# Prompt dilated attention: first head pair's values woven into half of the second pair's scores, copies of new rows in the tail stage

## The chip, the core and the metric

The kernel runs on one core of a Trainium2 chip. A core has five engines, each with an instruction queue of its own: TensorE (PE), VectorE (DVE), ScalarE (ACT), GpSimd (POOL) and SyncE (SP). SP and POOL issue nearly all DMAs here, through two queues that the same 16 DMA engines serve: SP's is the hardware queue (q1 in the profile), POOL's the software queue (q0). Engines wait for each other through semaphores that the kernel sets by hand. The metric is the device time of one execution in microseconds, as the median of several runs.

## What is computed

One inference step of a decoder layer, in float32: 1024 prompt rows and 8 x 8 sample rows of width 1024 are projected, run through two kinds of attention, mixed by gates, projected out, and run through a gated ConvFFN. Besides the results the step returns the new key and value rows. The change touches the prompt's dilated attention and those new rows:

```
DILATED_GROUPS = ((128, 1), (512, 4), (2048, 16))
def dilated_block(q, q_idx, k, v, window, dilation):
    ...
    s = jnp.einsum('bqhd,bqjhd->bhqj', q, kg).astype(jnp.float32) * (HEAD_DIM ** -0.5)
    s = jnp.where(valid[None, None], s, -jnp.inf)
    lse = jax.nn.logsumexp(s, axis=-1)
    p = jnp.exp(s - lse[..., None])
    o = jnp.einsum('bhqj,bqjhd->bqhd', p.astype(v.dtype), vg)
    return o, lse.transpose(0, 2, 1)

def dilated_mixture(q, groups):
    ...
    w = jax.nn.softmax(jnp.stack(lses, axis=0), axis=0)
    o = jnp.einsum('gbqh,gbqhd->bqhd', w.astype(outs[0].dtype), jnp.stack(outs, axis=0))
    ...
    kv_a = jnp.stack([ka, va], axis=3)
    new_kva = [kv_a[:, S - min(w, S):, g] for g, (w, _) in enumerate(DILATED_GROUPS)]
    new_kvb = jnp.stack([kb, vb], axis=2)
```

The outputs of the three groups are mixed by a softmax over their log-sums, so a head's values can be weighted only when its log-sums of all three groups are known.

## The kernel before

The program is a row of stages, each closed by a barrier of all engines (L139 to L143): the front stage projects the rows and writes queries, keys and values to `zs` in DRAM and the gates to `gs`; `prompt_dilated_stage` (names `pd_...`) does the dilated attention of the prompt; `prompt_stick_stage` and `sample_stage` follow; `tail_stage` (`tl_...`) does both gated projections, the output projection and the ConvFFN.

**Dilated stage.** Four heads are treated as two pairs (hp = 0, 1). A pair has H = 24 units, one for each of three groups (g) and eight row tiles (t); a unit has one or two key tiles of 128 (`near`). Units are numbered n = 0 to 47, the second pair's from 24. For a unit, TensorE turns the rows (L726) and multiplies queries by keys (`scores`, L739); VectorE adds the mask and takes the maximum (L656), and makes the bias `nm` (L661); ScalarE takes the exponentials in place in `pr` with their sums `den` (L616), and after each group the logarithm (L620); VectorE makes the log-sum `lse` (`log_sums`, L665). The three groups order rows differently, so SP stores `lse` to DRAM (`ls`, L578) and, once all eight stores of the pair have landed, loads all sums back in each group's order (`every`, L583). VectorE and ScalarE then make the factors (`shares`, L671 to L686, with `powers`, L624, in its middle), VectorE multiplies the probabilities by them (`scale`, L696), TensorE turns these (`turn_probs`, L748), ScalarE moves them out of PSUM (`move_probs`, L603), and TensorE multiplies by the values (`values`, L768, L773 or L778 by group) into `obank`; VectorE reads it out (`read_out`, L701).

The order on each engine is written out by hand. All 48 units' scores come first, and only then, pair by pair, shares, scaling, turns and values. On TensorE scores run at most two units ahead of VectorE (four score banks, two to a unit); a turn and the values of the unit before alternate.

POOL loads keys and the third group's values (L559, L566), waits until all value rows have landed, and then issues `copy_new_rows` (L487): 14 DMAs from `zs` to the outputs, in rows of 256 floats (and of 512 for `pb` and `sb`), DRAM to DRAM. It waits for them itself; nothing else does.

**Tail stage.** SP loads two blocks of the projection weights (`raw`, rows of 1024 floats) and the attention outputs of all four pairs (`oT`, rows of 1088 floats), six DMAs at once, then the other two weight blocks as their buffer comes free, the first two gates (`gate`) and small tables. ScalarE and VectorE split each into a high and a low part (L1713, L1717; L1837, L1841); TensorE multiplies (L461); VectorE multiplies by the gates (L1979, L1980), two for each of eight blocks of channels, and SP loads each gate of the next block when the one before has been used (L1668), with blocks of `w_o` between (L1631). POOL has no instruction of its own in this stage.

Of the kernel before, what the change touches and what calls it, by code (L numbers as in the profile page):

```python
# [515 lines left out]

def prompt_dilated_stage(nc, K, a, o, zs, ls, oTd):


    with stage(nc, "pd") as s:  # L520
# [5 lines left out]
        H, N = len(UNITS), 2 * len(UNITS)  # L526
# [10 lines left out]
        v_in = [s.sem(f"v_in{i}") for i in range(2)]  # L537
# [4 lines left out]
        ls_stored, every_in = [s.sem(f"ls_stored{i}") for i in range(2)], [s.sem(f"every_in{i}") for i in range(2)]  # L542
        v_done, o_done, o_stored, copied = (s.sem(n) for n in ("v_done", "o_done", "o_stored", "copied"))
        LOADS = [(0, 0), (0, 1), (1, None), (2, None)]
        row_count = [16, 16, 64, 32]
        block = s.ctx.enter_context(nc.Block())
# [42 lines left out]
        @block.gpsimd  # L589
        def _(pool):  # L590
            load_rows(pool, krow, KA, k_in)
            load_values(pool, (2,), v_in[1])
            pool.wait_ge(v_in[1], 2 * 16)
            pool.wait_ge(v_in[0], 6 * 16)
            copy_new_rows(pool, o, zs, copied)

        @block.scalar
        def _(act):
# [23 lines left out]
            def powers(hp):  # L622
                act.wait_ge(tops_done, hp + 1)
                act.activation(every[:, hp], every[:, hp], ACT.Exp).then_inc(powers_done, 1)  # L624

            def move_probs(n):
                if n >= 3:
                    act.wait_ge(v_done, n - 2)
                wide = at[n % H + 1] - at[n % H]
                move(H + n, pT[:, n % 3, 0:wide], wide)  # L630

            for u in range(H + 1):
                if u < H:
                    move_rows(u)
                if u >= 1:
                    exps(u - 1)
            for n in range(H, N):
                exps(n)
            for hp in range(2):
                powers(hp)  # L640
                for u in range(H):
                    move_probs(hp * H + u)

        @block.vector
        def _(dve):
# [56 lines left out]

            for n in range(N):
                scores(n)
                if n % QT == 2 and n >= QT:
                    log_sums(n // QT // 3 if n // QT % 3 else n // QT // 3 - 1, (n // QT - 1) % 3)
            log_sums(1, 2)
            for hp in range(2):
                shares(hp)
                for u in range(H):  # L710
                    scale(hp * H + u)
                    if hp == 1 and u == 3:
                        read_out(0)
            read_out(1)

        @block.tensor
        def _(pe):
# [64 lines left out]
            for u in range(H + 1):  # L782
                if u < H:
                    turn_rows(u)
                if u >= 1:
                    scores(u - 1)
            for n in range(H, N):
                scores(n)
            for n in range(N + 1):
                if n < N:  # L790
                    turn_probs(n)
                if n >= 1:
                    values(n - 1)

# [758 lines left out]

def tail_stage(nc, K, a, o, gs, oTd):


    with stage(nc, "tl") as s:
# [43 lines left out]

        small_in, gain_in, gain_f_in = s.sem("small_in"), s.sem("gain_in"), s.sem("gain_f_in")
        wp_in, o_in, g_in = [s.sem(f"wp_in{i}") for i in range(2)], [s.sem(f"o_in{i}") for i in range(4)], [s.sem(f"g_in{i}") for i in range(2)]
# [16 lines left out]
        def _(sp):  # L1620
# [51 lines left out]
            for i in range(3):  # L1672
                n = 3 if i < 2 else 2
# [31 lines left out]
            for i in range(YS):  # L1705
                sp.wait_ge(y_stored[i], 16 * len(range(i, RT, YS)))
            sp.wait_ge(out_stored, 16)

        @block.scalar
# [420 lines left out]
def program(nc, a, o, scratch):  # L2130
    zs, gs, oTd = scratch["zs"], scratch["gs"], scratch["oTd"]
    with ExitStack() as ctx:
# [12 lines left out]
        with ExitStack() as c1:  # L2145
            s1 = Store(nc, c1, "h1")
            hT_hi, hT_lo = s1.sb("hi", [P, KD, ROWS], F32R), s1.sb("lo", [P, KD, ROWS], F32R)
            front_stage(nc, K, a, o, hT_hi, hT_lo, zs, gs, copied)
        prompt_dilated_stage(nc, K, a, o, zs, scratch["ls"], oTd)
        with ExitStack() as c1:  # L2150
# [4 lines left out]
            sample_stage(nc, K, G, a, zs, oTd)  # L2155
        tail_stage(nc, K, a, o, gs, oTd)
        with nc.Block() as block:
# [56 lines left out]
```

## Time and profile before

| | us |
|---|---|
| median of 3 runs | 2141.88 (2140.56 to 2144.12) |
| profiled execution, its own time | 2144.74 |
| its span, first to last instruction | 2143.1 |
| dilated stage | from 530 to 676 |
| tail stage | from 1131 to the end |

The page of the whole execution has TensorE busy for 1919.3 us (90%), VectorE 997.1 (47%), ScalarE 590.8 (28%), POOL 116.8 (5%). A busy time says how long instructions of an engine were under way, not that they set the pace; in the views by time, a line stands for one or more instructions in a row, with its start, its length and, in brackets, how long the engine stood idle ahead of it and what released it. Landing times run from a DMA's issue to its completion. The granted clock (PEclk) is a share of TensorE's full 2.4 GHz; 0.5 is its lower level of 1.2 GHz.

### The profile page before, as it was taken

The page shows a single profiled execution, that of the slowest core. Times are in us where ns is not written, and L with a number is a line of the kernel's source. Part 1 is how long each engine was busy: PE and PEld are TensorE (multiplying, and loading weights), DVE is VectorE, ACT ScalarE, POOL GpSimd, SP SyncE. Part 2 cuts the span into 40 slices and gives each one's busy share as a digit, 9 for nine tenths or more (in the row PEclk, how much of TensorE's full clock was granted, in tenths as well). Part 3 has the DMA queues.
Part 4 walks back from the last instruction along what each step waited for, and adds up shares of the span by engine and source line. Part 5 has one row for each costly group of instructions (what it writes and reads, how often), then busy time and mean ns, then how long its engine had stood idle before and what let it go on. Part 6 is the DMA issues. An engine that isn't in the chain of part 4 may idle for free. (4 is left out here: it accounts for less than half of the span.)

```text
span 2143.1 us, 31609 instructions
## 1 busy us (share of the span) xinstructions
PE 1919.3 (90%) x11654; PEld 1622.3 (76%) x11654; DVE 997.1 (47%) x1960; ACT 590.8 (28%) x977; POOL 116.8 (5%) x211
## 2 busy tenths in 40 slices
PE   5999999999777755888885999999999999999985
PEld 4777778998444433656555888999999999999984
DVE  4302441000353872555556635555456545554555
ACT  3311001111663762333322123321221122212212
POOL 1000000000200201223210000000000000000000
PEclk9999999999677976999998999999999999999997
DMA  8554444111833905799946601211111111101102
GB/s 314 225 211 164 170 159 156 53 42 53 210 88 111 318 1 192 273 342 340 343 173 218 232 20 30 60 50 39 29 59 39 47 31 59 39 26 52 39 20 91
DMA packets 134188, 274.17 MB, mean 128 GB/s; under 512 B 23545, under 2 KB 75146, under 8 KB 130186
## 3 DMA queue, kind: packets, MB, share of 16 engines
q1 hardware_dynamic: 112570, 153.93, 21.5%
q0 software_dynamic: 21520, 118.91, 15.6%
q8 instruction: 65, 1.06, 0.2%
q14 instruction: 33, 0.27, 0.0%
HBM read 243.37 MB, written 79.10 MB: 150 GB/s over the span
## 5 line engine op out<-in xcount | busy, mean ns | idle before, releaser
L1939 DVE TENSOR_TENSOR tl_x<-tl_x,tl_ps 128x512 f32<-128x512 f32 (+1 forms) x198 | 135.8, 687 | 209.0 <-PE tl_ps L2096 209.0
L461 PE MATMUL tl_ps<-tl_T_lo,tl_up_hi 128*128 128x364 f32 (+1 forms) x1032 | 227.8, 329 | 0.0
L461 PE MATMUL tl_ps<-tl_T_hi,tl_up_lo 128*128 128x364 f32 (+1 forms) x1032 | 227.8, 329 | 0.0
L461 PE MATMUL tl_ps<-tl_T_hi,tl_up_hi 128*128 128x364 f32 (+1 forms) x1032 | 227.7, 329 | 0.0
L461 PEld LDWEIGHTS tl_ps<-tl_T_hi,tl_up_hi 128*128 128x128 f32 x1032 | 179.2, 188 | 1.4
L461 PEld LDWEIGHTS tl_ps<-tl_T_hi,tl_up_lo 128*128 128x128 f32 x1032 | 179.0, 188 | 0.0
L461 PEld LDWEIGHTS tl_ps<-tl_T_lo,tl_up_hi 128*128 128x128 f32 x1032 | 179.0, 188 | 0.0
L432 PE MATMUL fr_ps<-fr_w_hi,h_hi 128*128 128x512 f32 (+1 forms) x432 | 172.6, 400 | 0.0
L432 PE MATMUL fr_ps<-fr_w_lo,h_hi 128*128 128x512 f32 (+1 forms) x432 | 171.8, 398 | 0.0
L432 PE MATMUL fr_ps<-fr_w_hi,h_lo 128*128 128x512 f32 (+1 forms) x432 | 171.7, 397 | 0.0
L2096 PE MATMUL tl_ps<-tl_dn_hi,tl_f_hi 128*128 128x512 f32 (+1 forms) x396 | 157.1, 397 | 14.3 <-DVE tl_f_lo L1931 9.4
L2096 PE MATMUL tl_ps<-tl_dn_lo,tl_f_hi 128*128 128x512 f32 (+1 forms) x396 | 156.6, 396 | 0.0
L2096 PE MATMUL tl_ps<-tl_dn_hi,tl_f_lo 128*128 128x512 f32 (+1 forms) x396 | 156.3, 395 | 0.0
L350 DVE TENSOR_TENSOR fr_w_lo<-fr_raw,fr_w_hi 128x4096 fp32r<-128x4096 f32 x9 | 39.8, 4424 | 196.9 <-ACT fr_w_hi L254 196.9
L1760 ACT ACTIVATE tl_c<-tl_ps,tl_cb,tl_cw 128x728 f32<-128x728 f32 x44 | 42.2, 959 | 258.8 <-PE tl_ps L461 250.9
L1773 ACT ACTIVATE tl_f_hi<-tl_c 128x1088 fp32r<-128x1088 f32 x22 | 24.5, 1114 | 298.6 <-DVE tl_c L1929 298.6
L2096 PEld LDWEIGHTS tl_ps<-tl_dn_hi,tl_f_hi 128*128 128x128 f32 (+1 forms) x396 | 73.4, 185 | 32.4 <-DVE tl_f_lo L1931 9.7
L432 PEld LDWEIGHTS fr_ps<-fr_w_hi,h_lo 128*128 128x128 f32 (+1 forms) x432 | 79.4, 184 | 22.0
L432 PEld LDWEIGHTS fr_ps<-fr_w_hi,h_hi 128*128 128x128 f32 (+1 forms) x432 | 79.5, 184 | 21.7
L432 PEld LDWEIGHTS fr_ps<-fr_w_lo,h_hi 128*128 128x128 f32 (+1 forms) x432 | 79.4, 184 | 21.6
L1150 DVE COPY sm_kt<-sm_tbank 128x512 f32<-128x512 f32 x96 | 63.2, 658 | 65.8 <-PE sm_tbank L1412 65.4
L656 DVE CUSTOM_DVE_ANT_0 pd_pr<-pd_sbank,pd_mask 128x128 f32<-128x128 f32 (+1 forms) x96 | 29.9, 349 | 125.7 <-PE pd_sbank L739 125.4
(268 smaller groups left out, 3324.3 us busy)
## 6 DMA issues: line engine op xcount, KB each, us to landing
out_s<-in_cache POOLq DMA_DIRECT2D x8, 4080.0 KB, 21.4
tl_raw<-in_w_up SPq DMA_DIRECT2D x44, 512.0 KB, 4.8
fr_raw<-in_w_in POOLq DMA_DIRECT2D x9, 2048.0 KB, 9.7
pg_pages<-in_pool SPq DMA_DIRECT2D x64, 256.0 KB, 4.6
pg_pages<-in_pool POOLq DMA_DIRECT2D x64, 256.0 KB, 4.7
sm_pages<-in_pool POOLq DMA_DIRECT2D x64, 256.0 KB, 4.9
sm_pages<-in_pool SPq DMA_DIRECT2D x64, 256.0 KB, 4.8
zs<-fr_zt SPq DMA_DIRECT2D x48, 256.0 KB, 2.7
```

The lines of the kernel that those rows point to most:

```text
L350: dve.tensor_tensor(w_lo[:, p % 2, :, :], raw[:, p % 2, :, :], w_hi[:, p % 2, :, :].bitcast(F32), ALU.subtract).then_inc(lo_done, 1)
L432: last = pe.matmul(zbank[t % 3][0:n, :], h[:, k, t * P:t * P + n], w[:, p % 2, k, :], start=(m == 0), stop=(m == 3 * KD - 1))
L461: last = pe.matmul(out[:, n * 512:n * 512 + b - a], lhs, rhs[:, a:b], start=(i == 0), stop=(i == len(pairs) - 1))
L656: dve.tensor_tensor_reduce(out=pr[:, hp, at[u] + h * wide:at[u] + h * wide + wide], in0=sbank[:, bank:bank + wide], in1=mask[:, m0:m0 + wi ...
L1150: eng.tensor_copy(dst, src).then_inc(moved[1], 1)
L1760: act.activation(pieces(c[:, k, 0:FRONT]), front(u), ACT.Identity, bias=cb[:, ds(j + k * FT, 1)], scale=cw[:, 2, ds(j + k * FT, 1)]).then_ ...
L1773: act.activation(f_hi[:, u, :], c[:, 1, :], ACT.Copy).then_inc(f_hi_done, 1)
L1939: dve.tensor_tensor(x, x, dps[0:n, k * 512:k * 512 + 512], ALU.add).then_inc(added, 1)
L2096: last = pe.matmul(dps[0:n, k * 512:k * 512 + 512], x, w[:, k * 512:k * 512 + 512], start=(q == 0), stop=(q == 5))
```

## The change

Two edits. On TensorE, VectorE and ScalarE the first pair's shares are taken ahead of score unit 36 (H + LAG, LAG = 12). From there each score unit of the second pair is followed by one unit of the first pair: its scaling on VectorE, its move on ScalarE, its turn and the values of the unit before on TensorE. The other 12 units of the first pair, and then the whole second pair, follow as before. And `copy_new_rows` leaves the dilated stage: its 14 DMAs are issued by POOL at the start of the tail stage, with no wait ahead of them.

```diff
--- before.py
+++ after.py
@@ -514,7 +514,7 @@
     return [((slice(64 * part, 64 * part + 64), slice(0, QT)), by_class[part])]
 
 
-def prompt_dilated_stage(nc, K, a, o, zs, ls, oTd):
+def prompt_dilated_stage(nc, K, a, zs, ls, oTd):
 
 
     with stage(nc, "pd") as s:
@@ -540,7 +540,8 @@
         lden_done, lse_done, chain, tops_done, powers_done, share_done = (s.sem(n) for n in (
             "lden_done", "lse_done", "chain", "tops_done", "powers_done", "share_done"))
         ls_stored, every_in = [s.sem(f"ls_stored{i}") for i in range(2)], [s.sem(f"every_in{i}") for i in range(2)]
-        v_done, o_done, o_stored, copied = (s.sem(n) for n in ("v_done", "o_done", "o_stored", "copied"))
+        v_done, o_done, o_stored = (s.sem(n) for n in ("v_done", "o_done", "o_stored"))
+        LAG = H // 2
         LOADS = [(0, 0), (0, 1), (1, None), (2, None)]
         row_count = [16, 16, 64, 32]
         block = s.ctx.enter_context(nc.Block())
@@ -590,9 +591,6 @@
         def _(pool):
             load_rows(pool, krow, KA, k_in)
             load_values(pool, (2,), v_in[1])
-            pool.wait_ge(v_in[1], 2 * 16)
-            pool.wait_ge(v_in[0], 6 * 16)
-            copy_new_rows(pool, o, zs, copied)
 
         @block.scalar
         def _(act):
@@ -634,12 +632,17 @@
                     move_rows(u)
                 if u >= 1:
                     exps(u - 1)
-            for n in range(H, N):
+            for n in range(H, H + LAG):
                 exps(n)
-            for hp in range(2):
-                powers(hp)
-                for u in range(H):
-                    move_probs(hp * H + u)
+            powers(0)
+            for n in range(H + LAG, N):
+                exps(n)
+                move_probs(n - H - LAG)
+            for u in range(H - LAG, H):
+                move_probs(u)
+            powers(1)
+            for u in range(H):
+                move_probs(H + u)
 
         @block.vector
         def _(dve):
@@ -701,16 +704,21 @@
                     dve.tensor_copy(oT[:, hp, i * 512:i * 512 + 512], obank[:, i * 512:i * 512 + 512]).then_inc(o_done, 1)
 
             for n in range(N):
+                if n == H + LAG:
+                    shares(0)
                 scores(n)
+                if n >= H + LAG:
+                    scale(n - H - LAG)
                 if n % QT == 2 and n >= QT:
                     log_sums(n // QT // 3 if n // QT % 3 else n // QT // 3 - 1, (n // QT - 1) % 3)
             log_sums(1, 2)
-            for hp in range(2):
-                shares(hp)
-                for u in range(H):
-                    scale(hp * H + u)
-                    if hp == 1 and u == 3:
-                        read_out(0)
+            for u in range(H - LAG, H):
+                scale(u)
+            shares(1)
+            for u in range(H):
+                scale(H + u)
+                if u == 3:
+                    read_out(0)
             read_out(1)
 
         @block.tensor
@@ -784,13 +792,14 @@
                     turn_rows(u)
                 if u >= 1:
                     scores(u - 1)
-            for n in range(H, N):
-                scores(n)
-            for n in range(N + 1):
+            for n in range(H, N + 2 + H + LAG):
                 if n < N:
-                    turn_probs(n)
-                if n >= 1:
-                    values(n - 1)
+                    scores(n)
+                u = n - H - LAG - 1
+                if 0 <= u < N:
+                    turn_probs(u)
+                if u >= 1:
+                    values(u - 1)
 
 
 def prompt_stick_stage(nc, K, G, a, zs, oTd, extra_pool):
@@ -1551,7 +1560,7 @@
             turn_out_shared(NB - 1)
 
 
-def tail_stage(nc, K, a, o, gs, oTd):
+def tail_stage(nc, K, a, o, zs, gs, oTd):
 
 
     with stage(nc, "tl") as s:
@@ -1599,7 +1608,7 @@
         tp = ps[:, 2048:4096]
         ups, dps = ps[:, 0:3072], ps[:, 3072:4096]
 
-        small_in, gain_in, gain_f_in = s.sem("small_in"), s.sem("gain_in"), s.sem("gain_f_in")
+        small_in, gain_in, gain_f_in, rows_copied = s.sem("small_in"), s.sem("gain_in"), s.sem("gain_f_in"), s.sem("rows_copied")
         wp_in, o_in, g_in = [s.sem(f"wp_in{i}") for i in range(2)], [s.sem(f"o_in{i}") for i in range(4)], [s.sem(f"g_in{i}") for i in range(2)]
         wp_hi_done, wp_lo_done, o_hi_done, o_lo_done, m_ready, gated, summed, m_hi_done, m_lo_done = (s.sem(n) for n in (
             "wp_hi_done", "wp_lo_done", "o_hi_done", "o_lo_done", "m_ready", "gated", "summed", "m_hi_done", "m_lo_done"))
@@ -1706,6 +1715,10 @@
                 sp.wait_ge(y_stored[i], 16 * len(range(i, RT, YS)))
             sp.wait_ge(out_stored, 16)
 
+        @block.gpsimd
+        def _(pool):
+            copy_new_rows(pool, o, zs, rows_copied)
+
         @block.scalar
         def _(act):
             def head_o(k):
@@ -2146,14 +2159,14 @@
             s1 = Store(nc, c1, "h1")
             hT_hi, hT_lo = s1.sb("hi", [P, KD, ROWS], F32R), s1.sb("lo", [P, KD, ROWS], F32R)
             front_stage(nc, K, a, o, hT_hi, hT_lo, zs, gs, copied)
-        prompt_dilated_stage(nc, K, a, o, zs, scratch["ls"], oTd)
+        prompt_dilated_stage(nc, K, a, zs, scratch["ls"], oTd)
         with ExitStack() as c1:
             s1 = Store(nc, c1, "pg")
             G = {"pages": [s1.sb("pages", [P, PAGES, 512])], "table": s1.sb("table", [1, NB * PAGES], I32), "table_in": s1.sem("table_in"),
                  "page_in": [[s1.sem(f"page_in{u}{g}") for g in range(4)] for u in range(SLOTS)]}
             prompt_stick_stage(nc, K, G, a, zs, oTd, lambda pool: copy_caches(pool, a, o, copied, (0, 1)))
             sample_stage(nc, K, G, a, zs, oTd)
-        tail_stage(nc, K, a, o, gs, oTd)
+        tail_stage(nc, K, a, o, zs, gs, oTd)
         with nc.Block() as block:
             @block.sync
             def _(sp):
```

VectorE at score unit 36, before:

```order
L661 TENSOR_SCALAR pd_nm<-pd_mx 128x2
L656 ISA pd_pr,pd_mx<-pd_sbank,pd_mask 128x128
L656 ISA pd_mx 128x1
...
L661 TENSOR_SCALAR pd_nm<-pd_mx 128x2
L656 ISA pd_pr,pd_mx<-pd_sbank,pd_mask 128x256
```

The same place now (the line numbers are those of the changed file: L659 and L664 are the score unit, L674 to L689 the shares, L699 the scaling):

```order
L664 TENSOR_SCALAR pd_nm<-pd_mx 128x2
L674 TENSOR_TENSOR pd_top<-pd_every 128x48
L676 TENSOR_TENSOR pd_top<-pd_top,pd_every 128x48
L678 TENSOR_TENSOR pd_every<-pd_every,pd_top 128x144
L680 TENSOR_TENSOR pd_total<-pd_every 128x48
...
L689 TENSOR_TENSOR pd_share<-pd_every,pd_least 128x16 x3
L659 ISA pd_pr,pd_mx<-pd_sbank,pd_mask 128x128
...
L664 TENSOR_SCALAR pd_nm<-pd_mx 128x2
L699 TENSOR_SCALAR pd_pr<-pd_pr,pd_share 128x128 x2
L659 ISA pd_pr,pd_mx<-pd_sbank,pd_mask 128x256
```

The shares, with their wait for `every`, stand ahead of unit 36, and a scaling stands behind each score unit from there on.

TensorE at the end of the second pair's scores, before:

```order
L739 MATMUL pd_sbank<-pd_qk 128x256 x2
L739 MATMUL pd_sbank<-pd_qk 128x128 x16
L748 MATMUL pd_tbank<-all_ident,pd_pr 128x128 x6
L768 MATMUL pd_obank<-pd_pT,pd_vrow 64x128 x2
L748 MATMUL pd_tbank<-all_ident,pd_pr 128x128 x4
```

And now (L747 scores, L756 turns of probabilities, L776 values):

```order
L747 MATMUL pd_sbank<-pd_qk 128x256 x2
L756 MATMUL pd_tbank<-all_ident,pd_pr 128x128 x2
L747 MATMUL pd_sbank<-pd_qk 128x128 x2
L756 MATMUL pd_tbank<-all_ident,pd_pr 128x128 x4
L776 MATMUL pd_obank<-pd_pT,pd_vrow 64x128 x2
L747 MATMUL pd_sbank<-pd_qk 128x256 x2
```

The first turn stands behind score unit 37; ten score units (38 to 47) now stand between turns and values.

POOL's queue at the end of the stage before the tail and behind it, now (`L142` is the end of the stage's barrier; before, the 14 copies stood behind `pd_vrow<-zs` in the dilated stage):

```order
L139 UNCONDITIONAL_BRANCH
L142 ISA
L1718 UNCONDITIONAL_BRANCH
L494 DMA out_p1<-zs 128x256
L495 DMA out_s1<-zs 8x8x256
...
L498 DMA out_pb<-zs 1024x512
L499 DMA out_sb<-zs 64x512
```

The copies are the first thing that POOL issues in the tail.

## Rows read from the trace of the kernel before

**Rows 1.** Busy times by stretch: us, then each engine's, PEclk, DMA share, GB/s. Dilated stage.

```profile
530.00:676.00 146.00, 104.79 (x775) 67.57 (x773) 66.29 (x366) 83.08 (x275) 15.71 (x24) 0.77 0.46 121
```

**Rows 2.** SP's queue in time: start, length, line, DMA, count.

```profile
590.84 1.27 SPq L578 DMA_DIRECT2D ls<-pd_lse  x2
607.19 4.28 SPq L583 DMA_DIRECT2D pd_every<-ls  x8
```

**Rows 3.** VectorE in time, from the second pair's scores to the first scaling.

```profile
590.65 0.17 DVE L665 TENSOR_TENSOR pd_lse<-pd_lden,pd_nm 128x16 f32<-128x16 f32 x1
...
599.23 0.28 DVE L656 CUSTOM_DVE_ANT_0 pd_pr<-pd_sbank,pd_mask 128x128 f32<-128x128 f32 x1
...
607.93 0.29 DVE L656 CUSTOM_DVE_ANT_0 pd_pr<-pd_sbank,pd_mask 128x128 f32<-128x128 f32 x1 [0.16 <-PE pd_sbank L739]
...
611.26 0.17 DVE L665 TENSOR_TENSOR pd_lse<-pd_lden,pd_nm 128x16 f32<-128x16 f32 x1 [2.61 <-ACT pd_lden L620]
613.35 0.21 DVE L671 TENSOR_TENSOR pd_top<-pd_every 128x48 f32<-128x48 f32 x1 [1.92 <-DMA pd_every<-ls]
...
616.13 9.00 DVE L696 TENSOR_SCALAR pd_pr<-pd_pr,pd_share 128x128 f32<-128x128 f32 x38
```

**Rows 4.** DMA queues and landings: 580 to 608, 590 to 600, then landings 580:608 and 605:630.

```profile
q0 software_dynamic: 1792, 6.03, 71.1%
...
q0 software_dynamic: 839, 3.03, 100.2%
...
ls<-pd_lse SPq DMA_DIRECT2D x2, 4.0 KB, 14.3
...
ls<-pd_lse SPq DMA_DIRECT2D x4, 4.0 KB, 3.5
```

**Rows 5.** TensorE in time: two row and score steps, then three turns of probabilities.

```profile
562.79 0.49 PE L739 MATMUL pd_sbank<-pd_qk 64*128 64x128 f32 x4
563.21 0.44 PE L726 MATMUL pd_tbank<-all_ident,pd_qrow 128*128 128x128 f32 x2
...
616.67 1.64 PE L748 MATMUL pd_tbank<-all_ident,pd_pr 128*128 128x128 f32 x6 [8.77 <-DVE pd_pr L696]
...
631.00 0.44 PE L748 MATMUL pd_tbank<-all_ident,pd_pr 128*128 128x128 f32 x2
...
643.86 0.44 PE L748 MATMUL pd_tbank<-all_ident,pd_pr 128*128 128x128 f32 x2 [2.47 <-DVE pd_pr L696]
```

**Rows 6.** Waits from 1090 to 1205: us in total, times, longest.

```profile
PE tl_ps L461 <- DVE tl_wp_lo L1841: 17.2, 2, 15.8
...
DVE tl_part L1979 <- PE tl_ps L461: 2.0, 1, 2.0
```

**Rows 7.** Busy times by stretch, as in rows 1, at the tail's start.

```profile
1135.00:1140.00 5.00, 0.00 (x0) 0.00 (x0) 0.92 (x1) 2.06 (x2) 0.00 (x0) 0.50 1.01 411
1140.00:1150.00 10.00, 4.55 (x18) 4.28 (x18) 8.61 (x8) 6.17 (x6) 0.00 (x0) 0.64 0.85 325
1150.00:1160.00 10.00, 9.23 (x54) 8.96 (x54) 6.59 (x9) 1.11 (x1) 0.00 (x0) 1.00 0.63 205
```

**Rows 8.** POOL's queue in time: first and last copy of new rows.

```profile
580.88 0.55 POOL L494 DMA_DIRECT2D out_p<-zs  x1 [22.02 <-DMA pd_vrow<-zs]
...
588.94 0.53 POOL L499 DMA_DIRECT2D out_sb<-zs  x1
```

**Rows 9.** ScalarE in time: exponentials of units 40 on, last logarithm, a move.

```profile
604.73 0.39 ACT L616 ACTIVATE pd_pr<-pd_pr,pd_nm 128x128 f32<-128x128 f32 x1
...
611.01 0.22 ACT L620 ACTIVATE pd_lden<-pd_den 128x16 f32<-128x16 f32 x1
...
625.51 0.60 ACT L603 ACTIVATE pd_pT<-pd_tbank 128x512 f32<-128x512 f32 x1 [0.58 <-PE pd_tbank L748]
```

**Rows 10.** DMA queues from 10 to 15 us: packets, MB, share of the engines.

```profile
q0 software_dynamic: 286, 1.05, 53.2%
q1 hardware_dynamic: 296, 0.96, 48.8%
```

## The prediction

> **What bounds the kernel now.** I read the stages first. Over the prompt's dilated stage TensorE is busy 104.79 of 146 us and is granted 0.77 of its clock [rows 1]: it has slack, and something else paces it. SP's queue and VectorE's order in time show what. The last log-sum of the first head pair is written at 590.65, and SP has issued the last of its stores by 592.11 (590.84 + 1.27), yet the loads that read them back go out only at 607.19 [rows 2, 3]. A store of 4 KB takes 14.3 us to land there, against 3.5 us in a stretch without copies; the copies of new rows fill the DMA engines meanwhile (100.2% from 590 to 600) [rows 4]. VectorE starts the shares at 613.35 and scales the first unit at 616.13 [rows 3]. TensorE, idle for 8.77 us, turns that unit at 616.67, turns the thirteenth (u = 12) at 631.00, and the second pair's first at 643.86 [rows 5]. All later work of the stage hangs on this chain, and a barrier follows, so a microsecond here is a microsecond of the kernel.
>
> The tail's start is bound by loads: TensorE waits 17.2 us in all for the split projection weights [rows 6]. From 1135 to 1140 the DMA engines are full (1.01), in the next two stretches of ten microseconds they are at 0.85 and 0.63 [rows 7].
>
> **Copies out of the dilated stage.** Fourteen issues leave POOL's queue, the first at 580.88, the last at 588.94 and 0.53 long, so 8.6 us [rows 8]. Their traffic is 6.03 MB and 71.1% of 28 us, which is 19.9 us of all 16 engines [rows 4]. Without them I let the first pair's last store, issued about 591.6, land 3.5 us later, at 595.1 in place of 607.1. From the loads' issue to the start of the shares it was 613.35 - 607.19 = 6.16 us [rows 2, 3], so the shares can start at 601.3. Alone this would give little: in the old order VectorE isn't through with its log-sums until 611.26 + 0.17 = 611.43 [rows 3], so it would save 1.9 us.
>
> **The weave.** VectorE now asks for the first pair's shares ahead of score unit 36, which it reached at 599.23 [rows 3]. It waits 2.1 us for the loads; TensorE's scores, two units ahead at most, and ScalarE's exponentials wait behind it. The shares take 616.13 - 613.35 = 2.78, then unit 36 comes first (0.6), so the first scaling is at 604.7, 11.4 us earlier than before. From there TensorE does a score unit between turns and values. Ten are still ahead of it (38 to 47): nine of one key tile at 563.21 - 562.79 = 0.42 [rows 5] and one of two, taken as 0.63, make 4.4 us. The clock was low for the first units after the 8.77 us hole; it will be again after one of some 5 us, and on the added units that costs about 1 us. Before, turn and values of twelve units took 14.33 us, 1.2 each; with a score unit TensorE's step is 1.6. VectorE's is 0.79 (eleven score units from 599.23 to 607.93) + 0.47 (scaling, 9.00 us for 38, two to a unit) [rows 3]. ScalarE's is 0.79 (eight units from 604.73 to 611.01) + 0.60 for the move [rows 9]. Both are under 1.6, so TensorE paces the loop; 0.5 us is added for bounce between the three. Unit 12's turn comes 14.33 + 5.9 us after the first, and so 11.4 - 5.9 = 5.5 us earlier than before.
>
> Then the second pair's shares must not be late. Its last log-sum, at 611.26 before, now follows score 47, near 624; the last store's issue (0.7 on), its landing (3.5) and 6.16 for the loads give 634.4. TensorE's first pair ended some 2.5 us ahead of 643.86, and now at 641.4 - 5.5 = 635.9. The two are 1.5 us apart; where the loads are late they take the place of the wait that went. I take **-5 us** for the stage; bounds -8 (no low clock, no bounce) and +2 (each of 12 steps dearer by half a microsecond, and the loads late).
>
> **Copies into the tail.** This has no row in the trace of before: 19.9 us of DMA work are put where loads set the pace. POOL starts with SP and has all issued 8.6 us later. Up to the landing of the first gates near 1150, SP's queue uses 5 x 1.01 + 10 x 0.85 = 13.6 us and leaves 1.5 free [rows 7]. How two backlogged queues share is seen from 10 to 15 us: software queue 53.2%, hardware queue 48.8% [rows 10], even. By an even split the copies get as much as the loads, less some 1.5 us before the large ones are queued: 12 us by then, of which 1.5 lie in free time, so the gates land 10.5 us late. VectorE waited 2.0 us for TensorE after the first gate [rows 6], which takes up 2 of these. The other 8 us of copies meet engines at 0.63, 3.7 us free in ten [rows 7]; the gates of the next channels, loaded a few microseconds before need, lose 2 to 3 more. Sum **+11 us**, and nothing later. Bounds: if SP's large rows keep two thirds, the copies take 6.8, less 1.5 free and 2 absorbed, +3; if all the copies get ahead of the loads, 19.9 - 1.5 = +18. I stay near the even row, the nearest to two full queues. POOL's wait for its own completions has nothing queued behind it and ends long before the tail does.
>
> One rule speaks for a larger loss. In this trace the copies alone move 3.03 MB in 10 us, each byte read and written, 606 GB/s of memory traffic [rows 4]. The Trainium skill (DMA: Bandwidth & Descriptors, Specifications) names about 358 GB/s per core as the memory's limit; by it, as an estimate, the copies' 12.06 MB would hold the memory for 34 us, the tail would lose about 32, and the whole sum would be +27. The row is far over that limit, so nothing here is reckoned with it.
>
> **Sum.** -5 + 11 = +6 us. The profiled execution took 2144.74 (span 2143.1), 2.9 over the median of 2141.88; both should shift alike: about 2150.7 profiled, 2147.9 as the median.
>
> **Rivals.** (1) The loads keep their pace in the tail and the kernel gets faster. Mechanism: SP's loads are in rows of 4 KB, the copies in rows of 1 and 2 KB, so turns taken row by row favour SP, and the copies trickle through free time. It decides from the point where SP keeps over two thirds. Price: tail 0 to +4, stage -8 to -5, total -8 to -1, 2134 to 2141. For it: POOL needs 8.6 us to issue. Against it: the even row, and the 14.3 us stores. (2) The copies get ahead of the loads: tail +15 to +18, total +10 to +13, 2152 to 2155. For it: stores of a few transfers in flight went from 3.5 to 14.3 us. (3) The weave doesn't pay: the second pair's sums are late, or the three engines wait in turn; stage 0, tail +11, 2153. For it: VectorE blocks scores during the shares, and the slack above is 1.5 us. Against it: only the last pair of stores is left to issue then.
>
> **How the numbers follow.** Forecast 0.50, its own range 2142 to 2152; rival 1 0.22; rival 2 0.16; rival 3 0.12. About 0.2% (4.3 us) is what a measurement of this kernel can tell from no change. Of the forecast 0.18 lies within it and 0.32 above; of rival 1 0.13 lies below and 0.09 within; rival 2 lies above; of rival 3 0.01 within and 0.11 above. Together: faster 0.13, same 0.28, slower 0.59. The range runs from rival 1's middle to the upper end of rival 2: 2139 to 2156.
>
> **What would show it.** In the changed profile: the first pair's sums loaded back from near 595 and the shares near 601; TensorE's first turn of probabilities near 605, the second pair's first near 639; the stage some 5 us shorter. In the tail, counted from its start: the first product 3 to 6 us later, the first gates landing after more than 10 us, the two queues near even in its first 20 us, and the output projection about 11 us later. The prediction is wrong if the gates land in about 5 us, or if the dilated stage shows VectorE waiting several microseconds for the second pair's sums.

## The result and the profile after

The changed kernel takes 2147.31 us (median of 14 runs, 2143.04 to 2154.74) against 2143.61 for the one before on the same chip (14 runs, 2140.48 to 2148.83). The ratio is 1.0021, with a 95% interval of 1.0012 to 1.003: some 4.5 us slower, 2.6 to 6.4. The profiled execution took 2149.35 us, its span 2147.7 (before: 2144.74 and 2143.1).

I divide both spans at SP's first issues of each stage (mask, the next stage's first table, first projection weights, first rows of `x`). The dilated stage went from 140.8 to 137.0 us, the tail from its first issue to that of `x` from 70.4 to 79.7. The stages between, which the change doesn't touch, took 456.5 and 453.2; in the twelve other profiles below they range from 451.7 to 463.1, so a difference of the spans says little, and I go by stages and by medians.

SP's queue in the dilated stage, changed kernel (start, length, line, DMA, count):

```profile
590.65 1.24 SPq L579 DMA_DIRECT2D ls<-pd_lse  x2
594.70 4.74 SPq L584 DMA_DIRECT2D pd_every<-ls  x8
...
630.56 4.43 SPq L584 DMA_DIRECT2D pd_every<-ls  x8
```

The loads of the first pair's sums, at 607.19 before [rows 2], go out at 594.70, 4.1 us behind the stores. The landings from 580 to 600 (issues, KB each, median us to landing) say why; before it was 14.3 [rows 4]:

```profile
pd_every<-ls SPq DMA_DIRECT2D x4, 6.0 KB, 2.2
ls<-pd_lse SPq DMA_DIRECT2D x3, 2.0 KB, 3.8
ls<-pd_lse SPq DMA_DIRECT2D x3, 4.0 KB, 2.8
```

VectorE in time: the log-sum that ends the first pair's, its shares; the second pair's last log-sum, its shares; then, in the tail, the first two products with gates:

```profile
590.46 0.17 DVE L668 TENSOR_TENSOR pd_lse<-pd_lden,pd_nm 128x16 f32<-128x16 f32 x1
...
603.28 0.21 DVE L674 TENSOR_TENSOR pd_top<-pd_every 128x48 f32<-128x48 f32 x1 [4.58 <-DMA pd_every<-ls]
...
626.28 0.17 DVE L668 TENSOR_TENSOR pd_lse<-pd_lden,pd_nm 128x16 f32<-128x16 f32 x1 [0.71 <-ACT pd_lden L618]
...
638.11 0.21 DVE L674 TENSOR_TENSOR pd_top<-pd_every 128x48 f32<-128x48 f32 x1 [6.68 <-DMA pd_every<-ls]
...
1150.12 0.92 DVE L1992 TENSOR_TENSOR tl_part<-tl_ps,tl_gate 128x728 f32<-128x728 f32 x1 [0.43 <-DMA tl_gate<-gs]
...
1155.47 0.92 DVE L1992 TENSOR_TENSOR tl_part<-tl_ps,tl_gate 128x728 f32<-128x728 f32 x1 [3.99 <-PE tl_ps L461]
```

The first wait, 1.92 in [rows 3], is now 4.58, and there is a new one of 6.68 ahead of the second pair's shares. Both are for the sums to come back.

TensorE in time: the first turn, two score units inside the weave, the thirteenth turn, the second pair's first. They answer to [rows 5]; the step of the weave is 1.60 us (613.04, 614.64):

```profile
607.21 0.69 PE L756 MATMUL pd_tbank<-all_ident,pd_pr 128*128 128x128 f32 x2 [7.86 <-DVE pd_pr L699]
...
613.04 0.49 PE L747 MATMUL pd_sbank<-pd_qk 64*128 64x128 f32 x4
...
614.64 0.49 PE L747 MATMUL pd_sbank<-pd_qk 64*128 64x128 f32 x4
...
626.91 0.44 PE L756 MATMUL pd_tbank<-all_ident,pd_pr 128*128 128x128 f32 x2 [0.25 <-DVE pd_pr L699]
...
641.42 0.69 PE L756 MATMUL pd_tbank<-all_ident,pd_pr 128*128 128x128 f32 x2 [4.20 <-DVE pd_pr L699]
```

Counted from the stage's start, which was 1.4 us later than before, the thirteenth turn came 5.5 us earlier and the second pair's first only 3.8. Of both, 1.6 us lie ahead of the log-sum that ends the first pair's, where the edit changes no order; counted from that log-sum (590.46, before 590.65) the turns came 3.9 and 2.3 us earlier.

In the tail, SP's first issue is at 1127.24. POOL's first and last copy, which answer to [rows 8]:

```profile
1127.69 0.54 POOL L494 DMA_DIRECT2D out_p<-zs  x1 [44.01 <-POOLq L143]
...
1135.70 0.51 POOL L499 DMA_DIRECT2D out_sb<-zs  x1
```

Stretches at the tail's start, with the columns of [rows 1]:

```profile
1135.00:1140.00 5.00, 0.00 (x0) 0.00 (x0) 2.95 (x3) 3.13 (x3) 1.22 (x2) 0.50 1.02 403
1140.00:1150.00 10.00, 5.39 (x19) 5.15 (x20) 5.21 (x5) 3.26 (x4) 0.00 (x0) 0.67 1.02 411
1150.00:1160.00 10.00, 10.00 (x47) 10.00 (x48) 4.67 (x6) 1.11 (x1) 0.00 (x0) 0.75 1.03 375
```

The free time of the DMA engines in [rows 7] is gone. The queues from 1130 to 1150 (packets, MB, share of the engines), the landing of the first gates, and the waits from 1090 to 1205, with those of [rows 6] again. Behind them, the start of TensorE's second group of products, before and now, and VectorE's first sum of the output projection, now:

```profile
q1 hardware_dynamic: 1227, 4.62, 57.5%
q0 software_dynamic: 1089, 3.48, 44.5%
...
tl_gate<-gs SPq DMA_DIRECT2D x2, 544.0 KB, 10.2
...
tl_oT<-oTd SPq DMA_DIRECT2D x1, 544.0 KB, 12.3
```

```profile
PE tl_ps L461 <- DVE tl_wp_lo L1854: 21.9, 2, 17.7
```

```profile
1150.23 0.73 PE L461 MATMUL tl_ps<-tl_o_hi,tl_wp_hi 128*128 128x364 f32 x3 [1.39 <-DVE tl_wp_lo L1841]
...
1149.84 1.25 PE L461 MATMUL tl_ps<-tl_o_hi,tl_wp_hi 128*128 128x364 f32 x3 [4.20 <-DVE tl_wp_lo L1854]
...
1214.46 0.69 DVE L1868 TENSOR_TENSOR tl_x<-tl_x,tl_ps 128x512 f32<-128x512 f32 x1
```

SP issues its gates 13.4 us into the tail (before 11.6) and they take 10.2 us to land (before 5.0). VectorE's first product with a gate starts 22.9 us into the tail (1150.12 - 1127.24; before 1150.12 - 1132.93 = 17.2), the second 28.2 (before 20.6). TensorE starts its second group of products 22.6 us into the tail (before 17.3), later for the weights, and takes 5.4 us (1149.84 to 1155.27) at a clock of 0.52 where it took 3.1 at 1.00, so VectorE waits 3.99 us for it, not 2.0. The last of the loss comes from the gates of the next channels: 9.2 us at the fourth product, 9.3 at the issue of `x`. A wait of 0.70 us for the last gate still follows, and the first sum of the output projection comes 87.2 us into the tail against 77.0 (1209.93 before), 10.2 later.

### The profile page after: what moved, and what is told of

Read it like the earlier page. It is cut to its first block and busy times, and to the rows that moved or that the text cites. A ratio compares the mean times of both kernels' runs of the same rounds, so it can differ in the third digit from the quotient of the medians.

```text
span 2147.7 us, 31609 instructions
## 1 busy us (share of the span) xinstructions
PE 1916.6 (89%) x11654; PEld 1621.4 (75%) x11654; DVE 997.1 (46%) x1960; ACT 591.1 (28%) x977; POOL 116.7 (5%) x211
## 5 line engine op out<-in xcount | busy, mean ns | idle before, releaser
L2109 PE MATMUL tl_ps<-tl_dn_hi,tl_f_hi 128*128 128x512 f32 (+1 forms) x396 | 156.9, 396 | 14.3 <-DVE tl_f_lo L1944 9.3
L432 PEld LDWEIGHTS fr_ps<-fr_w_hi,h_lo 128*128 128x128 f32 (+1 forms) x432 | 79.2, 183 | 22.3
L659 DVE CUSTOM_DVE_ANT_0 pd_pr<-pd_sbank,pd_mask 128x128 f32<-128x128 f32 (+1 forms) x96 | 29.9, 349 | 128.0 <-PE pd_sbank L747 127.4
```

Source lines behind the costliest of these rows:

```text
L432: last = pe.matmul(zbank[t % 3][0:n, :], h[:, k, t * P:t * P + n], w[:, p % 2, k, :], start=(m == 0), stop=(m == 3 * KD - 1))
L659: dve.tensor_tensor_reduce(out=pr[:, hp, at[u] + h * wide:at[u] + h * wide + wide], in0=sbank[:, bank:bank + wide], in1=mask[:, m0:m0 + wi ...
L2109: last = pe.matmul(dps[0:n, k * 512:k * 512 + 512], x, w[:, k * 512:k * 512 + 512], start=(q == 0), stop=(q == 5))
```

## Experiments

The first four ran on one chip with 29 runs of the kernel before (2143.16), the next four on another with 32 (2144.06), then two with 19 (2142.88) and two with 22 (2144.32). "Third sum" is the time from the stage's first issue to the log-sum that ends the first pair's (590.65 in [rows 3]); "clock" is the granted clock in the 15 to 20 us ahead of it (from 35 us into the stage); "rest" is from that log-sum to the stage's end.

| kernel | third sum | clock | rest | tail to x | ratio (95%) |
|---|---|---|---|---|---|
| before | 55.0 | 0.50 | 85.8 | 70.4 | |
| changed | 53.5 | 0.67 | 83.6 | 79.7 | 1.0021 (1.0012 to 1.003) |
| e1 weave only | 50.6 | 0.93 | 94.8 | 70.1 | 1.0041 (1.0029 to 1.0053) |
| e2 copies only | 52.0 | 0.90 | 84.4 | 79.2 | 1.0023 (1.0014 to 1.0033) |
| e3 late copies | 52.3 | 0.80 | 83.9 | 70.2 | 0.9975 (0.9965 to 0.9986) |
| e6 after gates | 54.7 | 0.50 | 82.0 | 76.5 | 1.0009 (0.9996 to 1.0022) |
| e9 no weave, late copies | 50.7 | 0.93 | 83.4 | 70.2 | 0.9975 (0.9962 to 0.9988) |
| e7 late, LAG 16 | 51.0 | 0.94 | 80.9 | 70.3 | 0.9971 (0.9958 to 0.9985) |
| e8 late, split sums | 54.5 | 0.55 | 82.1 | 70.2 | 0.9965 (0.9949 to 0.9981) |
| e5 small copies | 54.1 | 0.50 | 82.5 | 75.2 | 1.0000 (0.9989 to 1.0012) |
| e10 late, LAG 16, split | 50.9 | 0.92 | 80.6 | 70.0 | 0.9977 (0.9963 to 0.9990) |
| e11 late, LAG 20, split | 52.6 | 0.66 | 82.2 | 70.2 | 0.9960 (0.9946 to 0.9974) |
| e12 = e3 again | 52.3 | 0.80 | 82.0 | 70.1 | 0.9985 (0.9976 to 0.9995) |
| e13 = e9 again | 53.0 | 0.66 | 83.6 | 70.0 | 0.9976 (0.9966 to 0.9986) |

Third sum, clock, rest and tail come from one profile each; e3 and e12 are one kernel, and their rests differ by 1.9 us.

**The weave alone.** The copies go back behind the loads of values:

```diff
@@ prompt_dilated_stage, POOL
             load_values(pool, (2,), v_in[1])
+            pool.wait_ge(v_in[1], 2 * 16)
+            pool.wait_ge(v_in[0], 6 * 16)
+            copy_new_rows(pool, o, zs, copied)
@@ tail_stage, POOL
-            copy_new_rows(pool, o, zs, rows_copied)
```

> The weave stays, the copies of new rows go back into the dilated stage. Stages are taken from the first issue of SP in one to its first issue in the next: 140.8 us for the dilated stage before, 137.1 in the changed kernel. Theory (the weave pays only when the first pair's sums come back early): VectorE asks for the shares at score unit 36, near 599, but the copies hold the sums until about 613, and twelve score units are still to do behind that, ten of them on TensorE's path, 5.9 us by the prediction's sum. Stage 146 to 147, whole kernel +6 against before. Rival (the weave gains by itself, since TensorE's hole is filled whatever the copies do): stage 138 to 139, whole kernel -2.

2151.64 us, 8.8 us slower than before by the ratio; the rest of the stage is 9.0 us longer. SP's queue of this kernel, then VectorE:

```profile
585.37 1.70 SPq L579 DMA_DIRECT2D ls<-pd_lse  x2
603.70 2.48 SPq L584 DMA_DIRECT2D pd_every<-ls  x5
```

```profile
609.72 0.21 DVE L677 TENSOR_TENSOR pd_top<-pd_every 128x48 f32<-128x48 f32 x1 [16.29 <-DMA pd_every<-ls]
```

VectorE stands still for 16.29 us with the second pair's scores behind it; in the old order it would have worked on them. Next to the copies the weave costs about twice what the whole change does. The stage took 145.4 us against the theory's 146 to 147, and the whole kernel lost more than the +6 forecast.

**The copies alone.** The order of before, the copies at the tail's start:

```diff
@@ prompt_dilated_stage, POOL
-            pool.wait_ge(v_in[1], 2 * 16)
-            pool.wait_ge(v_in[0], 6 * 16)
-            copy_new_rows(pool, o, zs, copied)
@@ tail_stage
+        @block.gpsimd
+        def _(pool):
+            copy_new_rows(pool, o, zs, rows_copied)
```

> The copies go to the tail, the order of before stays. Theory (two edits share the gain of the dilated stage): without copies the shares wait for VectorE's log-sums instead, 1.9 us earlier than before, so stage 139; the tail's start (first issue of SP to its first load of x, 70.4 before, 79.7 in the changed kernel) stays at 79 to 80. Whole kernel +7. Rival (the whole gain comes from the copies' leaving): stage 137, whole kernel +5.

2147.63 us, the changed kernel's ratio within its interval. VectorE in time, last log-sum and first shares:

```profile
608.90 0.17 DVE L662 TENSOR_TENSOR pd_lse<-pd_lden,pd_nm 128x16 f32<-128x16 f32 x1 [2.61 <-ACT pd_lden L617]
609.00 0.20 DVE L668 TENSOR_TENSOR pd_top<-pd_every 128x48 f32<-128x48 f32 x1
```

No wait for the sums is left, as the prediction said of the old order without copies; the "rest" is 1.4 us shorter, close to its 1.9. But the stage is 4.4 us shorter as a whole, and the theory, with 139 us for it, missed. The other 3.0 us lie ahead of the third sum. There the copies cost nothing by themselves. The stretch from the second log-sum to the third takes 11.4 us with them (before) and without them (changed), both at a clock of 0.50, and 9.7 us with them (e1) and without them (e9), both at 0.88. The second log-sum of before and of the changed kernel (their third are 590.65 in [rows 3] and 590.46 above), then the second and third of e1 and of e9:

```profile
579.25 0.17 DVE L665 TENSOR_TENSOR pd_lse<-pd_lden,pd_nm 128x16 f32<-128x16 f32 x1
...
579.06 0.17 DVE L668 TENSOR_TENSOR pd_lse<-pd_lden,pd_nm 128x16 f32<-128x16 f32 x1
...
575.52 0.17 DVE L671 TENSOR_TENSOR pd_lse<-pd_lden,pd_nm 128x16 f32<-128x16 f32 x1
...
585.17 0.17 DVE L671 TENSOR_TENSOR pd_lse<-pd_lden,pd_nm 128x16 f32<-128x16 f32 x1
...
576.58 0.17 DVE L662 TENSOR_TENSOR pd_lse<-pd_lden,pd_nm 128x16 f32<-128x16 f32 x1
...
586.24 0.17 DVE L662 TENSOR_TENSOR pd_lse<-pd_lden,pd_nm 128x16 f32<-128x16 f32 x1
```

**Late copies.** The changed kernel, with one wait ahead of the copies: for all rows of `x` to be normalised and turned, the wait that holds SP's first `down` weights too.

```diff
@@ tail_stage, POOL
+            pool.wait_ge(tp_ready, RT)
             copy_new_rows(pool, o, zs, rows_copied)
```

> The changed kernel, but POOL waits until all nine row tiles have been turned for the ConvFFN (near 1314) before it issues the copies; there the DMA engines are at 0.15 to 0.18. Theory (the tail's loss is DMA engines shared with loads that set the pace): tail's start back at 70 to 71, dilated stage 137 as in the changed kernel, nothing lost later; whole kernel -4 against before. Rival (the copies cost their engine time wherever they stand, since later loads of weights are slowed): -4 plus 5 to 10, that is +1 to +6.

2138.88 us, 0.25% under before: the tail's loss is gone in full (70.2), and the copies are free where TensorE sets the pace. The stretch 1313 to 1333 of this kernel, TensorE busy throughout while the DMA engines carry them:

```profile
1313.00:1333.00 20.00, 20.00 (x122) 20.00 (x121) 3.70 (x11) 3.08 (x5) 7.12 (x12) 1.00 0.96 319
```

**Copies once the second gate has landed.** The same with `pool.wait_ge(g_in[1], 16)`:

> The changed kernel, but POOL waits for the second gate's landing before it issues the copies, some 17 us into the tail. Theory (engine time is what counts, and the whole start of the tail is short of it): the first loads are free again, but the copies' 19.9 us meet loads at 0.63 to 0.70 for channel after channel, whose gates come only 1 to 3 us ahead of need; tail's start 74 to 77, whole kernel 0 to +3. Rival (only the first loads are tight, the channel loop absorbs copies in its free third): tail's start 70.5 to 71.5, whole kernel -3 to -4.

The median is 2145.18 us, +1.9 by the ratio. Tail 76.5, inside the range of the theory, as the median is: the first two products with gates keep their pace, and 6.1 us are lost on the loads behind them. Most of the price is not paid at the very first loads.

**The old order with late copies.** e3 without the weave:

```diff
@@ prompt_dilated_stage, VectorE (ScalarE and TensorE alike)
-                if n == H + LAG:
-                    shares(0)
-                if n >= H + LAG:
-                    scale(n - H - LAG)
+            for hp in range(2):
+                shares(hp)
+                for u in range(H):
+                    scale(hp * H + u)
```

> The order of before in the dilated stage, without the weave; the copies of new rows in the tail, and there after the wait that holds the output projection's own weight loads, as in e3_late_copies. It differs from e3 by the weave alone. Theory A (the copies' leaving gives the whole gain of the stage, the weave nothing): stage 136 to 137 us, tail up to x 70 to 71, 2138 to 2140 us, within 1 us of e3's 2138.9. Rival (the weave is worth about 3 us once the copies are gone, as the prediction had it: 5 in all, 1.9 of them by the copies): stage 139, 2141 to 2143 us.

2138.09 us, the ratio that e3 has. Theory A's median, 2138 to 2140, came; the stage was shorter than either said (134.1).

**The weave begun later.**

```diff
-        LAG = H // 2
+        LAG = 16
```

> e3_late_copies with the weave beginning four units later (LAG 16: first values beside score unit 40, not 36). In e3 VectorE waits 3.2 us for the first pair's sums and 6.0 us for the second's. Theory: four units at 0.79 cover the first wait, and the second pair's last log-sum comes about 3 us earlier, so the second wait shrinks by as much: stage 133 to 135 us, 2136 to 2138 us. Rival (TensorE sets the length, whatever the order): first wait gone, but the first values come as much later; stage 136 to 137, 2138.5 to 2140 us.

VectorE of this kernel, ahead of both shares:

```profile
600.32 0.21 DVE L674 TENSOR_TENSOR pd_top<-pd_every 128x48 f32<-128x48 f32 x1 [0.19 <-DMA pd_every<-ls]
...
630.12 0.21 DVE L674 TENSOR_TENSOR pd_top<-pd_every 128x48 f32<-128x48 f32 x1 [3.14 <-DMA pd_every<-ls]
```

The waits shrank from 3.17 and 6.04 in e3 to 0.19 and 3.14, as the theory said, and the rest to 80.9. The stage took 131.9, less than the theory's 133 to 135, but 1.3 us of its gain on e3 lie ahead of the third sum. The median moved less: 2137.77, inside the theory's range, with an interval that holds e3's and e9's ratios.

**Half of the loads of the sums on POOL's queue.** Each of the two loaders takes one of the two partition halves `p`, with a semaphore of its own:

```diff
-                for g in range(3):
-                    for p in range(2):
-                        ... sp.dma_start(every...).then_inc(every_in[hp], 16)
+                load_sums(sp, hp, 0)
@@ POOL, behind load_values
+            for hp in range(2):
+                pool.wait_ge(ls_stored[hp], 8 * 16)
+                load_sums(pool, hp, 1)
```

> e3_late_copies with half of the eight loads of each pair's sums issued by POOL's queue instead of all by SP's (4.3 to 4.7 us of issue for eight in SP's queue). Theory: what VectorE waits for is mostly the issue of these eight, one after the other; with four on each queue both starts of the shares come about 2 us earlier, and since the waits stand in one chain the stage loses 2 to 4 us: 132 to 134 us, 2135 to 2137 us. Rival (the landing of a small load, not the issues, sets the wait, or POOL's issues take longer than SP's): starts within 0.5 us of e3's, stage 136, 2138 to 2140 us.

POOL in time, then VectorE ahead of the second shares, here and, for comparison, in e3:

```profile
595.02 2.89 POOL L573 DMA_DIRECT2D pd_every<-ls  x4 [36.34 <-DMA ls<-pd_lse]
```

```profile
634.70 0.21 DVE L681 TENSOR_TENSOR pd_top<-pd_every 128x48 f32<-128x48 f32 x1 [3.51 <-DMA pd_every<-ls]
...
637.14 0.21 DVE L674 TENSOR_TENSOR pd_top<-pd_every 128x48 f32<-128x48 f32 x1 [6.04 <-DMA pd_every<-ls]
```

From the loads' issue to the second shares it took 4.9 us (629.83 to 634.70) against 7.0 in e3 (630.17 to 637.14): the eight issues, one behind the other, are 2 us of that path. For the first shares the gain is 0.1 us (6.9 against 7.1). The rest is 82.1 against 83.9 in e3 and 82.0 in its repetition, so the stage shows no sure gain. With 136.6 us it missed the theory's 132 to 134; the median, 2136.86, lies in the theory's range.

**Fewer bytes in the tail.** The changed kernel with `WINDOWS[:2]` in the loop of `copy_new_rows` and without `pb`. It leaves the third group's new rows and `pb` unwritten, and serves only to measure:

> The changed kernel with only the new rows of the first two window groups and the decode rows' part copied in the tail, some 28% of the bytes; the rows of the third group and the block of kept rows of the prompt's tail (pb) are not written at all. Theory (the tail loses time in proportion to the bytes that share the DMA engines with its loads): tail up to x 70.4 + 0.28 x 9.3 = 73 us, 71.5 to 74; 2141 to 2143 us. Rival (a fixed price: the order in which the queues begin, a low clock after a longer wait, or the many issues): tail 77 to 80 us, 2146 to 2148 us.

Tail 75.2, outside both forecasts; the median, 2143.08, is in the theory's range. Queues of this kernel from 1130 to 1150:

```profile
q1 hardware_dynamic: 1852, 5.82, 75.3%
q0 software_dynamic: 624, 1.71, 22.1%
```

28% of the bytes (1.71 of 6.03 MB) bring 52% of the loss (4.8 of 9.3 us). They take 4.4 us of the DMA engines (22.1% of 20), so those copies cost the tail about their whole time; the other 72%, 11.5 us of it, cost 4.5. So bytes beside the first, saturated loads look dear, and later ones seem to run partly in free time, as [rows 7] had it at 0.63; which bytes are dear is argued from the order of the issues, not shown.

**LAG 16 and 20 with split sums.**

> e8_split_sums with the weave beginning at unit 40 (LAG 16) as in e7_late_lag16. What e8 and e7 each shorten is the wait of VectorE for the sums; together they should leave 0 us ahead of the first shares and 0.5 to 1 us of the 3.1 that e7 still waited ahead of the second. Theory (the second pair's sums are the last late thing of the stage, and the clock is at its high level around 580 as in e7's profile): stage 130 to 132 us, 2134 to 2137 us. Rival (with e7's order TensorE sets the pace; the wait that goes is replaced by TensorE's own queue): stage 132 to 134, no better than e7 and e8, 2136.5 to 2138 us.

> The same with LAG 20: only four score units (44 to 47) are woven with values; e9_before_order_late stands for none (134.1 us stage), e10 for eight. Theory (a weave pays as long as it isn't paid for by a wait for sums, so fewer woven units give back part of it): stage 132 to 134 us, 2136 to 2138 us, at or above e10. Rival (what shortens the stage is only that the scores are not held up; the fewer woven the better): stage 130 to 132, at or below e10.

e10: rest 80.6, stage 131.5, the length of its theory; 2139.48 us, worse than its rival's 2136.5 to 2138 (one of its 12 runs took 3181.16 us at a mean clock of 0.56, the others had 0.95; it is left out of the ratio, and its cause is not known). VectorE still waited 1.65 us for the second pair's sums, where 0.5 to 1 were expected. e11: rest 82.2, stage 134.8, longer than both forecasts; no wait is left ahead of its second shares (624.70); 2133.67 us, the lowest median of all, 0.4% under before and under both forecasts. Profiles and medians put the two in opposite order; which LAG is best stays open.

**The pair again on one chip.**

> The kernel of e3_late_copies once more, now on one chip with its counterpart without the weave (e13). Counted from the first pair's last log-sum (the third of the stage) to the stage's end, e3 took 83.8 us, before 85.8. Theory A (with 12 woven units the weave is worth about 1 us over the old order): that stretch 82 to 84 us, and the median 0 to 2 us under e13's. Theory B (the weave as predicted, 3.1 us on top of the copies' leaving): median 3 us or more under e13's, stretch 3 us shorter than e13's.

> The kernel of e9_before_order_late once more beside e12. Theory A: from the third log-sum to the stage's end 83.4 to 84.4 us, as in e9 and e2 (1.4 to 2.4 under before's 85.8, the 1.9 of the prediction for the copies' leaving); where the stage as a whole differs by more, the difference lies ahead of the third log-sum and goes with the granted clock there (50.6 us at a high clock, 55 at a low one, whatever the kernel). Theory B: the third log-sum comes near 51 us only without copies or weave, and near 55 with them.

2140.83 with the weave, 2138.95 without: theory B of e12 is refuted, and e12's theory A missed too, which had the weave 0 to 2 us faster; the 1.9 us between the two medians lie within their intervals. The rest was 82.0 and 83.6, as both theories A had it. The third sum came at 53.0 without weave and copies, at a clock of 0.66, and at 50.6 in e1, which has both: it goes with the clock and not with the kernel, down the whole table.

## Why the prediction was right, and where not

It said +6 us, 2147.9; measured were +4.5 by the ratio and 2147.31. The sign and the shape, a gain in the dilated stage and a larger loss in the tail, were as forecast. That the total came so close is in part luck: in the stage two terms missed and cancel. And one sign of its own for being wrong did show: VectorE waited 6.68 us for the second pair's sums. Step by step:

- **Copies out of the dilated stage.** That the sums come back at once held: the store's landing fell from 14.3 to 2.8 us (3.5 assumed), so did the claim that the old order would then wait for nothing. Its worth, 1.9 us, is what the stretch behind the third sum shows (85.8 before; 84.4, 83.4 and 83.6 in e2, e9 and e13, mean -2.0). By the medians it is worth more. Taking the tail's own difference off each ratio, e2, e9 and e13 give -3.9, -5.2 and -4.8 us, each good to 2 to 3 us, and their mean of -4.6, as an estimate from the intervals, to about 1.4. **This step failed in size:** 1.9 for what the medians put at 4 to 5. In before's profile the other 3 us lie ahead of the third sum, at a clock of 0.50 (TensorE's lower level), where the copies alone can't be blamed: e1 has the copies there and a clock of 0.93, e5, e6 and e8 have none there and sit at 0.50 to 0.55, and at one clock the stretch from the second log-sum to the third is equally long with and without them. Whether the copies make the low level more frequent over many runs, no profile here tells; this part is open.
- **The weave.** Predicted at about 3.1 us on top, measured at none: e3 and e9 have one ratio, e13 is 0.9 thousandths (1.9 us) under e12, e2 is 0.2 thousandths over the changed kernel. The mean of the three pairs is 0.5 us against the weave, good to some 2 us as an estimate from the intervals, so a gain of 3.1 is ruled out and one of 1 is not. **Here the prediction failed too.** The step was 1.60, as reckoned, and the thirteenth turn 5.5 us earlier; but 1.6 us of that is the stretch ahead of the third sum, so the match is partly luck. What was mis-sized is the trip of the sums. From the loads' issue to the shares it took 8.6 us for the first pair (594.70 to 603.28) and 7.5 for the second, not the 6.16 of before; e3 has 7.1 and 7.0. Why is open. So VectorE waited 4.58 us for the first pair's sums, not 2.1. Counted from the stage's start the second pair's were due at 98.8 us (634.4), and came at 101.1: the log-sum 0.9 later than reckoned, then 11.8 us from it to the shares in place of 10.4 (store landing and loads 4.3 + 7.5, against 4.2 + 6.16). TensorE finished its first pair at 637.2, which counted from the stage's start is 635.9 in before, as forecast, and waited 4.20 us for the shares. The prediction named this near tie of 1.5 us and called it a rival; the margin was the error of its own terms. LAG 16 widens it by 3 us, and there the rest (80.9, 80.6) is about 3 us shorter than without a weave (mean 83.8), which the medians don't confirm.
- **The stage.** -5 forecast; -3.8 in the profile, of which -2.2 lie behind the third sum; -4.8 by the medians (1.0021 less the tail's 9.3 us), -5.7 with the tail's 10.2. The sum was right by luck, since the two misses cancel.
- **The copies in the tail.** +11 forecast; measured were +9.3 up to `x` and 10.2 at the output projection. The split was near even: 57.5% against 44.5% of the engines, packets 53 to 47. That the two queues take turns packet by packet is also what the Trainium skill states (DMA: Bandwidth & Descriptors, Queues, rings and completion order), and the trace agrees with its 1227 and 1089 packets. The loads and the copies together moved 411 GB/s from 1140 to 1150, and the loss was 9.3 us. The 358 GB/s per core of the Trainium skill (DMA: Bandwidth & Descriptors, Specifications), by which the sum would have been +27, did not bind this core. Three terms were off. The gates land 7 us late counted from the tail's start, not 10.5: from 1130 to 1150 the copies had 8.9 us of the engines (44.5% of 20), not 12. TensorE's late and slow second group adds 2 us, which the prediction had booked as slack. And the copies took 19.9 us of the engines before but 15.9 here (19.9% of the 80 us from 1125 to 1205). The first product was to come 3 to 6 us later and came 1.8 later (13.2 us into the tail against 11.4); only the second group was 5.3 late.
- **Rivals.** The loads' keeping their pace (tail 0 to +4) fell with the 57.5%. Its mechanism counted turns by rows of 1 and 2 KB against 4, but the copies' packets held 3.2 KB on average (3.48 MB in 1089) and the loads' 3.8. The copies' getting ahead (+15) fell with the 57.5% too. The third, sums late and no gain from the weave, had the right cause and the wrong total: it took the stage at 0, and the copies' leaving gave the whole gain without it. The prediction's range doesn't follow its own words: rival 1's middle is 2137.5 and rival 2 ends at 2155, not 2139 and 2156; nothing hangs on it here.

## What to carry to other kernels

When two halves of a change meet at one bottleneck, run each alone: here the half that reorders three engines gave nothing that the medians show (and cost 8.8 us without the other), and the half that moves 14 DMAs gave the gain. A bulk copy that nobody waits for belongs beside a stage that TensorE bounds, not beside one that starts on loads; one wait made +0.21% into -0.25%. A weave that asks for a result earlier needs the whole round trip of that result (store, landing, issues of the loads, landing) as its lead, with a margin over the error of the terms: 12 units of lead left a wait of 3.17 us for the first pair's sums and 6.04 for the second's (e3), 16 left 0.19 and 3.14 (e7).

## What was unexpected in the hardware

- The granted clock of a stretch in which all the kernels do the same work ranges from 0.50 to 0.94 between profiles, and with it the third log-sum comes 50.6 to 55.0 us into the stage. A stretch of a slow and of a fast one, before and then e9:

```profile
575.00:585.00 10.00, 9.88 (x46) 6.71 (x45) 4.04 (x31) 7.91 (x30) 4.12 (x8) 0.50 0.69 164
```

```profile
575.00:585.00 10.00, 7.30 (x55) 4.58 (x53) 5.83 (x45) 9.13 (x38) 0.00 (x0) 0.95 0.32 66
```

  The stage of one kernel, e9 and e13, took 134.1 and 136.6 us. A stage's length in one profile is good to some 3 us here, and the part ahead of the change must be read apart from the part behind it.
- A small store beside DRAM-to-DRAM copies on the other queue took 14.3 us to land (before), and 2.8 without them (changed).
- The same 6.03 MB of copies took 19.9 us of the DMA engines in the dilated stage and 15.9 beside the tail's loads.
